# Six column blocks of the channel mixer moved ahead of the last LN1

**Trace summary.** One profiled execution on the slowest core, in us unless ns is written; L12 is line 12 of the kernel. 1 busy time (PEld: TensorE's weight loads), 2 busy tenths in 40 slices (PEclk: granted clock), 3 DMA queues, 4 the chain that ended last, 5 costly groups with the idle time before them and its releaser, 6 DMA issues.

```text
span 3103.1 us, 67453 instructions; the slowest of 8 cores (3076.7 to 3103.1 us)
## 1 busy us (share of the span) xinstructions
PE 2388.6 (77%) x26884; PEld 1472.6 (47%) x26884; DVE 1602.7 (52%) x3825; ACT 1041.1 (34%) x2051; POOL 167.3 (5%) x320
## 2 busy tenths in 40 slices
PE   1777268772568888574788887769999999999993
PEld 1455135552423444234235444436666666666662
DVE  3565335553444666365445555365666215666447
ACT  3444214452222445341224444233333002333215
POOL 0000000000000000000000000010000010000000
PEclk9876567765757888687667687689999999999997
DMA  4320353326503322155023121273443455444442
GB/s 101 56 36 9 85 99 60 50 43 125 96 15 55 50 43 43 37 111 104 18 42 55 29 43 22 50 129 62 76 73 61 70 79 87 71 74 67 68 66 112
DMA packets 64101, 199.40 MB, mean 64 GB/s; under 512 B 12112, under 2 KB 19184, under 8 KB 59792
## 3 DMA queue, kind: packets, MB, share of 16 engines
q0 software_dynamic: 45408, 162.09, 32.1%
q1 hardware_dynamic: 18384, 32.99, 3.3%
HBM read 345.39 MB, written 11.74 MB: 115 GB/s over the span
## 4 chain that ended last, share of the span: by engine, by line
PE 67%; DVE 11%; ACT 8%; issue 7%; DMA 6%; SPq 1%; DVEq 0%; ACTq 0%; POOLq 0%
PE pb L377 53%; PE pb L378 14%; DMA wab<-w_att 3%; DMA wsl<-w_out 3%; ACT pT L921 1%; DVE hT L1234 1%; ACT Lb L991 1%; DVE R L1693 1%; ACT Wb L991 1%; DVE R L1772 1%; DVE Tb L1526 1%; DVE st L1243 1%; SPq L1842 1%; DVE stmp L1553 1%; ACT xnb L863 1%
## 5 line engine op out<-in xcount | busy, mean ns | idle before, releaser
L377 PE MATMUL pb<-h1T,wsl 128*128 128x354 bf16 (+1 forms) x4224 | 637.3, 313 | 24.4 <-DVE h1T L1710 24.4
L377 PEld LDWEIGHTS pb<-h1T,wsl 128*128 128x128 bf16 x4224 | 408.7, 97 | 252.6 <-issue 24.5
L377 PE MATMUL pb<-hT,wsl 128*128 128x512 bf16 (+2 forms) x2000 | 424.2, 367 | 23.7 <-ACT tha L956 10.2
L1180 ACT ACTIVATE acc<-pb,cvb,cvw 128x352 f32<-128x352 f32 (+1 forms) x264 | 170.2, 645 | 574.7 <-PE pb L377 400.1
L377 PE MATMUL pb<-actT,wsl 128*128 128x352 bf16 (+1 forms) x2112 | 316.0, 312 | 0.0
L377 PEld LDWEIGHTS pb<-hT,wsl 128*128 128x128 bf16 x2000 | 164.4, 106 | 217.6 <-issue 103.0
L377 PEld LDWEIGHTS pb<-actT,wsl 128*128 128x128 bf16 x2112 | 204.5, 97 | 111.1
L1724 DVE SCALAR_TENSOR_TENSOR acc<-pb,cvw,acc 128x352 f32<-128x352 f32 (+1 forms) x264 | 154.2, 584 | 188.5 <-ACT acc L1180 185.0
L377 PE MATMUL pb<-mixT,wsl 128*128 128x512 bf16 (+2 forms) x1024 | 139.6, 299 | 68.3 <-DMA wsl<-w_out 48.4
L377 PE MATMUL pb<-wab,hT 128*128 128x256 bf16 (+1 forms) x816 | 110.0, 302 | 95.3 <-DMA wab<-w_att 94.2
L1727 DVE SCALAR_TENSOR_TENSOR acc<-pb,cvw,acc 128x352 f32<-128x352 f32 (+1 forms) x264 | 154.2, 584 | 28.7 <-DVE acc L1724 1.4
(11 more groups left out here) (280 smaller groups left out, 3627.5 us busy)
## 6 DMA issues: line engine op xcount, KB each, us to landing
wsl<-w_rw POOLq DMA_DIRECT2D x98, 512.0 KB, 5.3
wsl<-w_up POOLq DMA_DIRECT2D x88, 512.0 KB, 5.2
wsl<-w_out POOLq DMA_DIRECT2D x48, 512.0 KB, 6.3
wsl<-w_dn POOLq DMA_DIRECT2D x64, 352.0 KB, 5.2
xt<-xseq SPq DMA_DIRECT2D x16, 1024.0 KB, 8.2
wab<-w_att POOLq DMA_DIRECT2D x15, 1024.0 KB, 10.2
y_main<-R SPq DMA_DIRECT2D x16, 512.0 KB, 2.7
h_d<-mixT SPq DMA_DIRECT2D x1, 2048.0 KB, 15.4
```

The source lines that it names most:

```text
L377: return pe.matmul(out, lhsT, rhs, start=start, stop=stop)
L1180: act.activation(acc[:, 0:n], pb[:, 2:2 + n], AF.Identity, bias=cvb[:, ft:ft + 1], scale=cvw[:, ft, 2:3]).then_inc(*s.inc("act_done", ("cv ...
```

**Old kernel.**

| what | value |
|---|---|
| median of 3 runs | 3105.61 us (3105.25 to 3129.59) |
| profiled execution, its own time | 3104.7 us |
| its span, slowest core (core 4) | 3103.1 us |
| spans of the 8 cores | 3076.7 to 3103.1 us |
| TensorE busy | 2388.6 us (77%) |
| VectorE busy | 1602.7 us (52%) |
| ScalarE busy | 1041.1 us (34%) |
| up projection's matmuls (h1T, wsl) | 4224, 637.3 us busy, 24.4 us idle before them |
| convolution on ScalarE (line 1180) | mean 645 ns |
| convolution on VectorE (lines 1724, 1727) | mean 584 ns each |

**Computes.**

```python
def conv_ffn(x, conv_prev, lp):
    T = x.shape[1]
    up = x @ lp['w_up']
    ext = jnp.concatenate([conv_prev, up], axis=1)
    c = lp['conv_b']
    for i in range(CONV_W):
        c = c + ext[:, i:i + T] * lp['conv_w'][i]
    gate, val = c[..., :D_FF], c[..., D_FF:]
    y = (jax.nn.gelu(gate, approximate=False) * val) @ lp['w_down']
    return y, ext[:, -(CONV_W - 1):]
...
h = layer_norm(ALPHA * h + m, ln1_g[l], ln1_b[l])
f, cb = conv_ffn(h, cf, lp)
h = layer_norm(ALPHA * h + f, ln2_g[l], ln2_b[l])
```

**Patch.** The first half's up tiles are walked in another order: column block 0 of tiles 0 to 5 first, then all that is left in the old order. ScalarE and VectorE walk the same order. TensorE no longer waits for the end of the output stage on every engine: it waits until the PSUM banks of that stage have been read, for column block 0 then only for the load of h1 of group 2 and the halo columns (event h1_head), and for the other blocks for the end of LN1 and the zero columns. The halo copy moves to the start of the last output stage on VectorE.

```diff
@@ -23,6 +23,15 @@
 NSLOT = 8
 LOADS = [x for g in range(2) for x in [("up", 44 * g + i) for i in range(44)] + [("dn", g, i // 2, i % 2) for i in range(32)]]
 NA, NS = 15, 16
+FIRST = 6
+
+
+def up_order(g):
+
+    ahead = [(ft, 0) for ft in range(FIRST)] if g == 0 else []
+    return ahead + [(ft, ci) for ft in range(44 * g, 44 * g + 44) for ci in range(3) if (ft, ci) not in ahead]
+
+
 SLOT = {x: i % NSLOT for i, x in enumerate(LOADS)}
 
 
@@ -794,20 +803,19 @@
             end(("out", gi))
             prev = ("out", gi)
 
-        begin(prev)
+        for w in s.need("pe", *[("rd", u) for u in RINGS[("out", NG - 1)].held.values()]):
+            pe.wait_ge(*w)
         ring = RINGS["ffn"]
         for g in range(2):
-            for ft in range(44 * g, 44 * g + 44):
+            for ft, ci in up_order(g):
+                c0, n = YCH[ci]
                 wt = wsl[SLOT[("up", ft)]]
-                for w in s.need("pe", ("ld", "up", ft)):
+                pb, free = ring.take(("up", ft, ci))
+                for w in s.need("pe", ("ld", "up", ft), *([("h1_ld",), ("h1_head",)] if ci == 0 else [("h1w", NG - 1, 15), ("h1_fix",)]), *free):
                     pe.wait_ge(*w)
-                for ci, (c0, n) in enumerate(YCH):
-                    pb, free = ring.take(("up", ft, ci))
-                    for w in s.need("pe", ("h1w", NG - 1, 15), *([("h1_ld",), ("h1_fix",)] if ci == 0 else [("h1_fix",)]), *free):
-                        pe.wait_ge(*w)
-                    for kc in range(16):
-                        r_ = mm(pb[:, 0:n + 2], wt[:, kc, :], h1T[:, kc, c0:c0 + n + 2], kc == 0, kc == 15)
-                    r_.then_inc(*s.inc("pe_done", ("up", ft, ci), ("used", "up", ft)))
+                for kc in range(16):
+                    r_ = mm(pb[:, 0:n + 2], wt[:, kc, :], h1T[:, kc, c0:c0 + n + 2], kc == 0, kc == 15)
+                r_.then_inc(*s.inc("pe_done", ("up", ft, ci), ("used", "up", ft)))
             for f in range(16):
                 for ci, (c0, n) in enumerate(YCH):
                     pb, free = ring.take(("dn", g, f, ci))
@@ -1180,11 +1188,10 @@
             act.activation(acc[:, 0:n], pb[:, 2:2 + n], AF.Identity, bias=cvb[:, ft:ft + 1], scale=cvw[:, ft, 2:3]).then_inc(*s.inc("act_done", ("cv2", ft, ci)))
 
         for g in range(2):
-            for j in range(22 * g, 22 * g + 22):
-                for ci in range(3):
-                    affine(2 * j, ci)
-                for ci, (c0, n) in enumerate(YCH):
-                    affine(2 * j + 1, ci)
+            for ft, ci in up_order(g):
+                affine(ft, ci)
+                if ft % 2 == 1:
+                    j, n = ft // 2, YCH[ci][1]
                     for w in s.need("act", ("cv0", 2 * j, ci)):
                         act.wait_ge(*w)
                     act.activation(accs[ci][:, 0:n], accs[ci][:, 0:n], AF.Gelu).then_inc(*s.inc("act_done", ("gelu", j, ci)))
@@ -1653,6 +1660,8 @@
                 continue
             begin(prev)
             ring = RINGS[("out", gi)]
+            if gi == NG - 1:
+                dve.tensor_copy(h1T[:, :, 0:2], h1halo[:]).then_inc(*s.inc("dve_done", ("h1_head",)))
             nxt = tiles_of(GR[gi + 1]) if gi < NG - 1 else []
             cs = slice(oc, TW)
             for f in range(17):
@@ -1706,31 +1715,30 @@
         for w in s.need("dve", ("out_st2",)):
             dve.wait_ge(*w)
         dve.memset(onesD[:], 1.0 / D)
-        dve.memset(h1T[:, :, 1026:1028], 0.0)
-        dve.tensor_copy(h1T[:, :, 0:2], h1halo[:]).then_inc(*s.inc("dve_done", ("h1_fix",)))
+        dve.memset(h1T[:, :, 1026:1028], 0.0).then_inc(*s.inc("dve_done", ("h1_fix",)))
         for g in range(2):
-            for ft in range(44 * g, 44 * g + 44):
+            for ft, ci in up_order(g):
                 j = ft // 2
-                for ci, (c0, n) in enumerate(YCH):
-                    pb = ring.at(("up", ft, ci))
-                    acc = accs[(ft % 2) * 3 + ci]
-                    if ci == 2:
-                        for w in s.need("dve", ("up", ft, ci)):
-                            dve.wait_ge(*w)
-                        dve.tensor_copy(pb[:, 322:324], cvs[:, ft, :])
-                        dve.tensor_copy(cvo[:, :, ft, :], pb[:, 320:388].rearrange("p (a b) -> p a b", b=34)[:, :, 0:2]).then_inc(*s.inc("dve_done", ("cvs", ft)))
-                    for w in s.need("dve", ("up", ft, ci), ("cv2", ft, ci)):
+                c0, n = YCH[ci]
+                pb = ring.at(("up", ft, ci))
+                acc = accs[(ft % 2) * 3 + ci]
+                if ci == 2:
+                    for w in s.need("dve", ("up", ft, ci)):
                         dve.wait_ge(*w)
-                    dve.scalar_tensor_tensor(acc[:, 0:n], pb[:, 1:1 + n], cvw[:, ft, 1:2], acc[:, 0:n], ALU.mult, ALU.add).then_inc(*s.inc("dve_done", ("cv1", ft, ci)))
-                    for w in s.need("dve", ("cv1", ft, ci), *([("cvs", ft)] if ci == 2 else [])):
+                    dve.tensor_copy(pb[:, 322:324], cvs[:, ft, :])
+                    dve.tensor_copy(cvo[:, :, ft, :], pb[:, 320:388].rearrange("p (a b) -> p a b", b=34)[:, :, 0:2]).then_inc(*s.inc("dve_done", ("cvs", ft)))
+                for w in s.need("dve", ("up", ft, ci), ("cv2", ft, ci)):
+                    dve.wait_ge(*w)
+                dve.scalar_tensor_tensor(acc[:, 0:n], pb[:, 1:1 + n], cvw[:, ft, 1:2], acc[:, 0:n], ALU.mult, ALU.add).then_inc(*s.inc("dve_done", ("cv1", ft, ci)))
+                for w in s.need("dve", ("cv1", ft, ci), *([("cvs", ft)] if ci == 2 else [])):
+                    dve.wait_ge(*w)
+                dve.scalar_tensor_tensor(acc[:, 0:n], pb[:, 0:n], cvw[:, ft, 0:1], acc[:, 0:n], ALU.mult, ALU.add).then_inc(
+                    *s.inc("dve_done", ("cv0", ft, ci), ("rd", ("up", ft, ci))))
+                if ft % 2 == 1:
+                    for w in s.need("dve", ("gelu", j, ci), ("cv0", ft, ci), *([("dn", 0, 15, 2)] if g == 1 else [])):
                         dve.wait_ge(*w)
-                    dve.scalar_tensor_tensor(acc[:, 0:n], pb[:, 0:n], cvw[:, ft, 0:1], acc[:, 0:n], ALU.mult, ALU.add).then_inc(
-                        *s.inc("dve_done", ("cv0", ft, ci), ("rd", ("up", ft, ci))))
-                    if ft % 2 == 1:
-                        for w in s.need("dve", ("gelu", j, ci), ("cv0", ft, ci), *([("dn", 0, 15, 2)] if g == 1 else [])):
-                            dve.wait_ge(*w)
-                        dve.tensor_tensor(actT[:, j - 22 * g, c0:c0 + n], accs[ci][:, 0:n], acc[:, 0:n], ALU.mult).then_inc(
-                            *s.inc("dve_done", ("prod", j, ci), ("actT", g, j - 22 * g, ci)))
+                    dve.tensor_tensor(actT[:, j - 22 * g, c0:c0 + n], accs[ci][:, 0:n], acc[:, 0:n], ALU.mult).then_inc(
+                        *s.inc("dve_done", ("prod", j, ci), ("actT", g, j - 22 * g, ci)))
             for f in range(16):
                 for ci, (c0, n) in enumerate(YCH):
                     pb = ring.at(("dn", g, f, ci))
```

**Outcome.** The edit saved 0.66% of the run time.

| | before | after |
|---|---|---|
| ratio of the mean times, to before | 1 | 0.9934, 95% interval 0.9912 to 0.9957 |
| time by that ratio | 3105.6 us | 3085.1 us |
| profiled execution, its own time | 3104.7 us | 3089.08 us |
| its span, slowest core | 3103.1 us (core 4) | 3087.5 us (core 1) |
| idle of TensorE between the moment matmuls and the rest of the mixer | 24.4 us | 2.1 + 6.4 us |

The kernel is 0.66% faster, 20.5 us by the ratio. The median of the changed kernel's executions is 3089.09 us; the ratio leaves disturbed executions out, so it is not the ratio of the medians. It is a ratio of means over six executions of before and ten of the changed kernel, and one of the six took 3129.59 us where the other five took 3105.25 to 3107.93 us.

A forecast was written before the change was run, and what follows sets the result against it. The prediction took the kernel from the last output stage on to be bound by TensorE, one 956 us matmul chain after a 24.4 us idle gap. Six blocks moved into the gap save 14.4 us: 3105.6 - 14.4 = 3091.2 us, range 3086 to 3098.

The forecast's parts named there:

- Only the gap matters, and six blocks are worth 6 x 2.4 = 14.4 us: TensorE's 24.4 us idle under LN1: six blocks of 16 matmuls move in, 2.4 us each at full clock, saving 14.4 us.
- They fit: In the LN1 gap: sixth weight load there by 2087 us, blocks run 2074.6 to near 2091.3 us, first block 4.8 us.
- The clock falls in that rest and comes back as before: TensorE idles some 6 us after the blocks; the restart's clock cost of about 2.3 us is neither saved nor doubled.
- Six banks full of results that ScalarE and VectorE have not read when LN1 ends cause no lasting stall: Behind LN1: reading takes 12 us in all, TensorE needs the new tiles' banks only after about 19 us.
- The total is 3091.2 us, between 3086 and 3098: Whole kernel: 3105.6 - 14.4 us; faster by over 1% 0.02, within 1% 0.96, slower by over 1% 0.02.
- The strongest rival: Theory 2 of the follow-up runs: something ahead of the mixer also shortened, by 2 to 6 us; no chance given.

**Why the prediction's mechanism held and its range did not.**

The main cause of the measured outcome: the 96 matmuls of six column blocks moved into TensorE's idle gap under the last LN1, and the stretch behind LN1 became shorter by what they take at full clock. This stretch is measured from the moment VectorE sets the two zero columns, right behind LN1, to the kernel's end. It went from 1006.3 us to 991.6 us in the mean of the eight cores, 14.7 us, and was 14.5 us shorter in a second profiled execution. With the same order of tiles but the wait for LN1 put back, it was 1006.1 us and the kernel no faster than before (ratio 1.0015, interval 0.9993 to 1.0037). With one block ahead it was 2.6 us shorter, with three 7.5 us (mean of six cores; the other two lost clock late in the mixer): 2.4 to 2.6 us a block.

Point by point:

- *Only the gap matters, and six blocks are worth 6 x 2.4 = 14.4 us.* Right: 14.7 and 14.5 us in the traces. TensorE's idle time fell from 24.42 us to 2.06 + 6.40 us, 16.0 us less. That is more than the gain, because the blocks filled 16.2 us of the gap, part of it at half clock, and saved what they take at full clock behind it.
- *They fit: the weights land in time and the blocks end some 6 us before LN1 does.* Right. The blocks were to take 16.7 us and leave 6 us; they took 16.24 us, 1.8 us of that for half clock where 2.4 us were forecast, and left 6.40 us, with no wait for a weight on the slowest core (0.3 us on one other). LN1 itself was as long as before, 23.54 to 23.56 us from the last moment reads to the zero columns on all cores.
- *The clock falls in that rest and comes back as before, so its cost is neither saved nor doubled.* Right on the slowest core: 0.50 for 5.1 us after the restart at 2095.9 us, against some 4.5 us after the restart before. On one other core it was 2.8 us.
- *Six banks full of results that ScalarE and VectorE have not read when LN1 ends cause no lasting stall.* Right: VectorE ends the third pair's product at 2107.8 us, 12.5 us after ScalarE took the first bank (forecast 12), and TensorE has no bank wait.
- *The total is 3091.2 us, between 3086 and 3098.* The measured ratio, 0.9934, gives 3085.1 us, below the lower end. The step that failed is the range around the sum. The term for the six blocks was right, 14.4 us forecast and 14.7 us measured; but everything else was put at nothing, the 3105.6 us of before were taken as fixed, and the range was drawn from what could go wrong with the blocks alone. It left out how much the stages ahead of the mixer vary between executions. In the profiled execution of before the eight spans lie between 3076.7 and 3103.1 us, while the stretch from the zero columns to the end lies between 1005.4 and 1006.8 us on all of them; nearly the whole difference between cores arises ahead of the mixer, and the slowest core carries it into the time. Between executions it is the same: VectorE began the sums of the last output stage at 1989.6 and 1985.2 us in two profiled executions of the changed kernel (means of the eight cores), and at 1998.5 us with the new order and the old wait, which runs the same code up to there.

Where the 20.5 us come from beyond 14.7: one execution of before took 3129.59 us, against a mean of 3106.0 us of the five others in the ratio. It lifts before's mean by 3.9 us; without it the ratio would be 3089.45 / 3106.02 = 0.9947, 16.6 us, or 3089.0 us, inside the range. As a ratio the forecast is 0.9954, which lies in the measured interval of 0.9912 to 0.9957. Measured again, beside 30 executions of before, the same kernel gave 0.9951, 15.2 us. As far as the runs show, the miss came from scatter that the range did not allow for, and not from the mechanism.

The strongest rival was that the change also shortened something ahead of the mixer (program layout, or the halo copy that moved). The kernel with the new order and the old wait has both, and came out no faster; its interval leaves room for 2.2 us at most. What stays open is a remainder of some 2.5 us: over all cores of the executions in that second measurement the mean span fell by 17.0 us (3088.2 to 3071.2), standard error 1.2, where the stretch behind LN1 explains 14.5. That is about two standard errors. With one block and with three blocks ahead, the mean span fell by 3.8 and 8.5 us, 1.2 and 1.0 us more than the stretch explains, which is within the standard error of 1.1. The last output stage holds none of it: from VectorE's first sum to the zero columns it took 92.0 us before (mean of the eight cores) and 91.9 and 92.2 us in the changed kernel. Whether anything ahead of that stage became shorter is not shown. Taking the copy of the halo away from behind LN1 accounts for 0.06 us at most: TensorE starts 0.65 us after ScalarE's last write to h1T, 0.71 before.

**What to carry to other kernels.**

An idle gap under a serial stage can be filled with work whose input is ready earlier; the gain is what that work would have taken behind the stage, however slowly it runs in the gap, as long as it ends before the stage does. Check the three supplies first: weights landed, banks free, and the engines that empty the banks able to catch up. Where a change is worth half a per cent, set the range by the spread of the whole execution as well as by the change's own terms, and prove the change in its own stretch of the trace, where here the spread over cores was 1.4 us against 26 us for the span.

**What the runs showed of the hardware that was not expected.**

TensorE's clock did not rise after the same busy time everywhere, and in the gap this made no difference. On core 7 of the changed kernel the six blocks ran nearly all at full clock. Its timeline and its busy time by stretch:

```profile
2044.61 14.56 PE L386 MATMUL pb<-h1T,wsl 128*128 128x354 bf16 x96 [1.74 <-DVE T L1696]
2067.25 63.02 PE L386 MATMUL pb<-h1T,wsl 128*128 128x354 bf16 x409 [8.07 <-DVE h1T L1718]
```

```profile
2042.40:2044.60 2.20, 0.48 (x3) 0.36 (x3) 1.14 (x3) 1.39 (x5) 0.00 (x0) 0.91 1.07 190
2044.60:2047.00 2.40, 2.39 (x16) 1.56 (x17) 2.07 (x4) 1.39 (x3) 0.00 (x0) 1.00 1.04 208
...
2067.20:2069.00 1.80, 1.75 (x7) 0.92 (x8) 1.38 (x3) 0.86 (x3) 0.00 (x0) 0.50 0.00 0
2069.00:2071.00 2.00, 2.00 (x11) 1.16 (x10) 1.04 (x3) 1.64 (x2) 0.00 (x0) 0.73 0.00 0
2071.00:2073.00 2.00, 2.00 (x16) 1.27 (x14) 1.05 (x3) 1.18 (x2) 0.00 (x0) 1.00 0.04 8
```

They took 14.56 us instead of the slowest core's 16.24, and the 1.7 us went into a longer wait for LN1 (8.07 us instead of 6.40): blocks and wait together are 22.6 us on both cores. After that wait the clock was 0.50 until 2070.0 us and 0.91 over the next half microsecond, so it rose some 2.8 us after the restart at 2067.25, where the slowest core took 5.1 us. The stretch from the zero columns to the end fits that: 990.9 us on core 7 and 991.9 us on the slowest, where 2.3 us less at half clock are worth some 1.2 us, an estimate from the two levels.

In the profiled execution with three blocks ahead, cores 4 and 5 lost clock in the last part of the mixer. On core 4:

```profile
2700.00:2800.00 100.00, 100.00 (x667) 64.28 (x666) 61.77 (x133) 35.22 (x63) 7.39 (x14) 1.00 0.45 73
2800.00:2900.00 100.00, 100.00 (x606) 61.95 (x604) 52.31 (x110) 27.50 (x50) 7.53 (x14) 0.90 0.34 55
2900.00:3000.00 100.00, 100.00 (x594) 61.72 (x592) 42.51 (x81) 13.44 (x27) 9.52 (x18) 0.88 0.43 68
```

With TensorE busy throughout, the matmuls fell from 667 to 594 in 100 us, and the stretch from the zero columns to the end grew from 998.8 us on six cores to 1023.9 and 1024.3 us on these two. What sets this off the runs do not show.
